# The fourth piece of the modulation rows on VectorE, and the first unit of pointwise 1 between the transposes of x

**Profile.** How to read it: one execution, slowest core, us unless ns; L and a number is a source line. 1 busy time by engine, 2 the same in 40 slices (tenths; PEclk the granted TensorE clock), 3 DMA queues, 4 the chain that set the end, 5 groups by cost and what they waited for, 6 DMA issues and landing times.

```text
span 1762.3 us, 25737 instructions
## 1 busy us (share of the span) xinstructions
PE 1663.2 (94%) x8031; PEld 1369.1 (78%) x8032; DVE 994.0 (56%) x1269; ACT 639.1 (36%) x926; POOL 302.6 (17%) x465
## 2 busy tenths in 40 slices
PE   6999999999996899999469999999999999999997
PEld 3588888988886687887358888888887888888885
DVE  1445455566668777773765763836585845362322
ACT  2511172222314765662313632525254623241100
POOL 0000010121111010111011322322233322222121
PEclk9999999999998899998569999999999999999998
DMA  8655434345547244332355594666668664422110
GB/s 311 237 202 173 173 112 102 94 101 126 98 104 203 81 154 143 108 108 74 153 181 205 194 351 140 229 227 216 246 219 314 237 263 179 138 83 78 60 60 24
DMA packets 141255, 286.39 MB, mean 163 GB/s; under 512 B 13920, under 2 KB 73360, under 8 KB 141200
## 3 DMA queue, kind: packets, MB, share of 16 engines
q1 hardware_dynamic: 111040, 187.07, 32.8%
q0 software_dynamic: 30160, 98.59, 16.3%
HBM read 235.27 MB, written 58.20 MB: 167 GB/s over the span
## 4 chain that ended last, share of the span: by engine, by line
PE 44%; DVE 3%; DMA 2%; issue 2%; DVEq 0%; ACT 0%; POOL 0%; POOLq 0%
PE bank L1405 13%; PE bank L1407 13%; PE bank L1406 13%; PE bank L1400 2%; PE bank L1465 1%; PE bank L1429 1%; DMA acc<-out_dram,aidx 1%; DMA out_dram<-acc,sidx 1%; DMA xg<-h_scratch,idx 0%; DVE wi_l L1265 0%; DVE acc L1574 0%; DVE xT_l L1551 0%; DMA rb<-in_router_bias_dram 0%; DVE ysb L1571 0%; DVE hid L1564 0%
## 5 line engine op out<-in xcount | busy, mean ns | idle before, releaser
L1405 PE MATMUL bank<-wi_h,xT_h 128*128 128x512 f32 x752 | 298.7, 397 | 6.7 <-issue 5.0
L1407 PE MATMUL bank<-wi_h,xT_l 128*128 128x512 f32 x752 | 294.4, 391 | 0.0
L1406 PE MATMUL bank<-wi_l,xT_h 128*128 128x512 f32 x752 | 293.8, 391 | 0.0
L511 PE MATMUL bank<-hT_h,w_h 128*128 128x512 f32 x512 | 203.8, 398 | 0.0
L513 PE MATMUL bank<-hT_h,w_l 128*128 128x512 f32 x512 | 199.5, 390 | 0.0
L512 PE MATMUL bank<-hT_l,w_h 128*128 128x512 f32 x512 | 199.5, 390 | 0.0
L1564 DVE SCALAR_TENSOR_TENSOR hid<-gate,w_slot,bank 128x512 f32<-128x512 f32 x47 | 35.1, 746 | 242.7 <-ACT gate L1493 242.7
L1405 PEld LDWEIGHTS bank<-wi_h,xT_h 128*128 128x128 f32 x752 | 141.9, 189 | 36.0 <-issue 7.9
L1407 PEld LDWEIGHTS bank<-wi_h,xT_l 128*128 128x128 f32 x752 | 141.8, 189 | 30.6
L1406 PEld LDWEIGHTS bank<-wi_l,xT_h 128*128 128x128 f32 x752 | 142.1, 189 | 28.5
L1265 DVE TENSOR_TENSOR wi_l<-wi,wi_h 128x1024 fp32r<-128x1024 f32 x128 | 150.8, 1222 | 11.4 <-ACT wi_h L1283 3.9
(11 more groups left out here) (248 smaller groups left out, 2977.7 us busy)
## 6 DMA issues: line engine op xcount, KB each, us to landing
wi<-in_moe_w_in_dram SPq DMA_DIRECT2D x128, 512.0 KB, 6.1
wo<-in_moe_w_out_dram SPq DMA_DIRECT2D x64, 512.0 KB, 5.6
w1r<-in_conv_w_pw_dram SPq DMA_DIRECT2D x32, 512.0 KB, 4.3
ada<-in_w_ada_dram SPq DMA_DIRECT2D x7, 2048.0 KB, 11.1
uv<-in_w_ada_dram SPq DMA_DIRECT2D x5, 2048.0 KB, 8.3
u_scratch<-misc POOLq DMA_DIRECT2D x32, 256.0 KB, 2.6
uv<-u_scratch SPq DMA_DIRECT2D x64, 128.0 KB, 4.6
out_dram<-uv POOLq DMA_DIRECT2D x16, 512.0 KB, 5.2
```

The source lines that it names most:

```text
L511: pe.matmul(ps, a_h, b_h, start=first, stop=False)
L1405: pe.matmul(ps, a_h, b_h, start=first, stop=False)
L1406: pe.matmul(ps, a_h, b_l, start=False, stop=False)
L1407: return pe.matmul(ps, a_l, b_h, start=False, stop=last)
```

**Old kernel.**

- median of 3 runs: 1767.51 us (1761.4 to 1768.2)
- the profiled execution: 1764.12 us, span 1762.3 us
- TensorE busy: 1663.2 us, 94% of the span
- VectorE busy: 994.0 us, 56%
- ScalarE busy: 639.1 us, 36%
- DMA: 286.39 MB, mean 163 GB/s
- TensorE busy from 0 to 55 us: 37.53 us
- TensorE busy from 55 to 84 us: 27.70 us
- one multiplication of `gemv` (median): 752 ns

**Task.**

```python
mods = silu(c) @ w_ada + b_ada                      # (1, 6*D)
sh1, sc1, g1, sh2, sc2, g2 = split(mods, 6)
h = rms_norm(x, norm_mix_g) * (1 + sc1) + sh1
a, g = split(h @ w_pw1 + b_pw1, 2)                  # pointwise 1
u = a * sigmoid(g)
u = causal_depthwise_conv(u, w_dw, width 31) + b_dw
y = silu(layer_norm(u)) @ w_pw2 + b_pw2             # pointwise 2
x = x + g1 * y
h = rms_norm(x, norm_ffn_g) * (1 + sc2) + sh2
x = x + g2 * grouped_moe(h)                         # 16 experts, top 2
```

**Modification.** Piece 3 of the modulation rows (the fourth) is loaded before the first two pieces of w1, in two halves of k, with the first half on a semaphore of its own. VectorE multiplies it (`gemv`), and `fold_mods` takes the place of TensorE's `mods(3)`. VectorE's splits `w1_lo(0)` and `w1_lo(1)` move from ahead of the fourth row to behind the splits of h for k = 0 and k = 5. TensorE transposes x for k = 0 and 1 ahead of pointwise 1, and for k + 2 within its first unit. ScalarE scales x ahead of its copies of w1. The counts of `consts` take in one semaphore that is dropped.

```diff
@@ -245,6 +245,12 @@
                     j = MODS[n]
                     if n >= 4:
                         sp.wait_ge(mods_row, n - 1 if n >= 6 else n - 3)
+                    if n == 3:
+                        half_k = w_ada[0].rearrange("(k p) n -> p k n", p=P)[:, :, j * H:(j + 1) * H]
+                        sp.dma_start(ada_slice(n)[:, 0:4, :], half_k[:, 0:4, :]).then_inc(ada3_half, 16)
+                        sp.dma_start(ada_slice(n)[:, 4:KD, :], half_k[:, 4:KD, :]).then_inc(ada_in[3], 16)
+                        sp.dma_start(bada_row(n), b_ada[:, j * H:(j + 1) * H].to_broadcast([P, H])).then_inc(ada_in[3], 16)
+                        return
                     sp.dma_start(ada_slice(n), w_ada[0].rearrange("(k p) n -> p k n", p=P)[:, :, j * H:(j + 1) * H]).then_inc(ada_ready(n)[0], 16)
                     sp.dma_start(bada_row(n), b_ada[:, j * H:(j + 1) * H].to_broadcast([P, H])).then_inc(ada_ready(n)[0], 16)
 
@@ -338,9 +344,9 @@
                     load_ada(sp, 1)
                     load_x(sp, 0)
                     load_ada(sp, 2)
+                    load_ada(sp, 3)
                     load_w1(sp, 0)
                     load_w1(sp, 1)
-                    load_ada(sp, 3)
                     load_w1(sp, 2)
                     load_w1(sp, 3)
                     sp.dma_start(rw[:], router_w.rearrange("(k p) e -> p k e", p=P)).then_inc(side_in, 16)
@@ -501,9 +507,13 @@
                         last = pe.matmul(ps[:], csil_bc[:, k, :], ada_slice(n)[:, k, :], start=(k == 0), stop=(k == KD - 1))
                     last.then_inc(mods_full, 1)
 
+                def parts_to(n):
+
+                    return 1 if n < 6 else n - 4
+
                 def fold_mods(pe, n):
 
-                    pe.wait_ge(part_step, KD * (n - 5))
+                    pe.wait_ge(part_step, KD * parts_to(n))
                     pe.wait_ge(mods_row, n - 1)
                     pe.matmul(ps_z[n % 2][:], ones_mean[:], part, start=True, stop=True).then_inc(mods_full, 1)
 
@@ -519,6 +529,8 @@
                     if j >= 2:
                         pe.wait_ge(glu_done if value else sig_done, j - 1)
                     for k in range(KD):
+                        if j == 0 and value == 0 and k + 2 < KD:
+                            transpose_x(pe, 0, k + 2)
                         if C % KD == 0 and not value:
                             pe.wait_ge(hl_done, KD * (2 * (C // KD) + s_b) + k + 1)
                         if with_x is not None and k % 2:
@@ -599,21 +611,21 @@
 
                 @block.tensor
                 def _(pe):
-                    pe.wait_ge(consts, 1)
+                    pe.wait_ge(consts, 2)
                     pe.wait_ge(vec_in, 80)
                     pe.transpose(ps_t[0][:, 0:6 * KD], vec_rows[:], ident[0:6 * KD, 0:6 * KD]).then_inc(vec_full, 1)
                     pe.wait_ge(vec_done, 2)
                     for n in range(3):
                         mods(pe, n)
                     for n in range(4):
-                        if n == 2:
-                            mods(pe, 3)
+                        if n == 3:
+                            fold_mods(pe, 3)
                         pe.wait_ge(mods_row, n + 1)
                         for k in range(4):
                             at_k = (4 * (n % 2) + k) * P
                             last = pe.transpose((ps_g + ps_a)[n][:, k * P:(k + 1) * P], mod_rows[n // 2][:, at_k:at_k + P], ident[:])
                         last.then_inc(row_t, 1)
-                    for k in range(KD):
+                    for k in range(2):
                         transpose_x(pe, 0, k)
                     pe.wait_ge(cols_done, 4)
                     for C in range(KD):
@@ -763,10 +775,10 @@
                     act.wait_ge(vec_done, 1)
                     act.activation(csil[:], vec[:, V_C:V_C + KD], ACT.Silu).then_inc(csil_done, 1)
                     square_x(act, 0)
+                    for i in range(TT):
+                        scale_x(act, 0, i)
                     w1_hi(act, 0)
                     w1_hi(act, 1)
-                    for i in range(TT):
-                        scale_x(act, 0, i)
                     act.wait_ge(cols_done, 5)
                     for k in range(KD):
                         modulate_h(act, 0, k)
@@ -861,12 +873,17 @@
                 def gemv(dve, n, k0, k1):
                     for k in range(k0, k1):
                         if k == 0:
-                            dve.wait_ge(*ada_ready(n))
-                            dve.wait_ge(mods_full, n)
-                            dve.tensor_scalar(part, ada[n % 2][:, 0, :], csil_d[:, 0:1], None, ALU.mult).then_inc(part_step, 1)
+                            if n == 3:
+                                dve.wait_ge(ada3_half, 16)
+                            else:
+                                dve.wait_ge(*ada_ready(n))
+                                dve.wait_ge(mods_full, n)
+                            dve.tensor_scalar(part, ada_slice(n)[:, 0, :], csil_d[:, 0:1], None, ALU.mult).then_inc(part_step, 1)
                         else:
-                            dve.wait_ge(part_step, KD * (n - 6) + k)
-                            dve.scalar_tensor_tensor(out=part, in0=ada[n % 2][:, k, :], scalar=csil_d[:, k:k + 1], in1=part,
+                            if n == 3 and k == 4:
+                                dve.wait_ge(*ada_ready(3))
+                            dve.wait_ge(part_step, KD * (parts_to(n) - 1) + k)
+                            dve.scalar_tensor_tensor(out=part, in0=ada_slice(n)[:, k, :], scalar=csil_d[:, k:k + 1], in1=part,
                                                      op0=ALU.mult, op1=ALU.add).then_inc(part_step, 1)
 
                 def split_h(dve, b, k):
@@ -1031,9 +1048,8 @@
                     mods_to_row(dve, 1)
                     mods_to_row(dve, 2)
                     for n in range(4):
-                        if n == 2:
-                            w1_lo(dve, 0)
-                            w1_lo(dve, 1)
+                        if n == 3:
+                            gemv(dve, 3, 0, KD)
                             mods_to_row(dve, 3)
                         dve.wait_ge(row_t, n + 1)
                         dve.tensor_copy(cols[:, 4 * n:4 * n + 4],
@@ -1043,6 +1059,8 @@
                                              op0=ALU.add, op1=ALU.mult).then_inc(cols_done, 1)
                     for k in range(KD):
                         split_h(dve, 0, k)
+                        if k in (0, 5):
+                            w1_lo(dve, k // 5)
                     for C in range(KD):
                         w1_lo(dve, 2 * C + 2)
                         if 1 <= C < KD - 1:
```

More of the change, by code:

```diff
@@ L180, in kernel_program @@
                 MODS = (0, 1, 2, 3, 4, 5, 8, 9, 6, 7, 10, 11)
-                consts, ident0 = fs("consts"), fs("ident0")
+                consts, ada3_half = fs("consts"), fs("ada3_half")
                 vec_in, side_in = fs("vec_in"), fs("side_in")
@@ L449, in _ @@
                 def _(pool):
-                    pool.memset(ident[:], 0.0).then_inc(ident0, 1)
-                    pool.wait_ge(ident0, 1)
+                    pool.memset(ident[:], 0.0).then_inc(consts, 1)
+                    pool.wait_ge(consts, 1)
                     pool.affine_select(out=ident[:], in_=ident[:], compare_op=ALU.not_equal, fill=1.0, base=0,
@@ L456, in _ @@
                     pool.memset(hl_f32, 0.0).then_inc(consts, 1)
-                    pool.wait_ge(consts, 4)
+                    pool.wait_ge(consts, 5)
                     pool.memset(hl_f32[0:1, :], 1.0).then_inc(consts, 1)
                     pool.memset(hl_f32[LO:LO + 1, :], 1.0).then_inc(consts, 1)
-                    pool.wait_ge(consts, 6)
+                    pool.wait_ge(consts, 7)
                     rstd_of_x(pool, 0)
@@ L1022, in _ @@
                     dve.wait_ge(ones_done, 1)
-                    dve.wait_ge(consts, 6)
+                    dve.wait_ge(consts, 7)
                     dve.tensor_copy(ones_hl[:], hl_f32).then_inc(ones_done, 1)
```

**Outcome.** The kernel now needs 1.2% more time.

The changed kernel took 1785.1 us (median of 3 runs, 1781.1 to 1786.42) against 1767.51 us: a ratio of 1.0118, with a 95% interval of 1.0091 to 1.0146. It is slower, by 17.6 us on the medians and by some 21 us by the ratio (0.0118 of 1767.51), and above the forecast range of 1765 to 1779 us.

The account below looks back on a forecast made before the run. TensorE is nearly always busy from 84 us, so the start of block 1 decides; transfers held behind VectorE's splits make it 6.4 us late. Nothing takes that back: +6 us, 1772 us, range 1765 to 1779.

Parts of the forecast that it names:

- the held queue: SyncE's loads: the fourth w1 piece waits for VectorE's second split, near 57.4 us, with small rows, piece 4 and x behind.
- the wait for piece 4: TensorE ahead of piece 4's product: piece 4 of the modulation rows lands near 68, so TensorE waits some 2.5 us.
- the late x: Block 1's input: x follows near 73.4, scaling starts at 76.1, first transpose near 80.4 instead of 74.03, 6.4 us late.
- an unchanged remainder of the kernel: After block 1's first product, which slips likewise from 84.03: nothing behind it takes the delay back, so +6 us in sum.
- From the release to x: Load queue after the second split: 3.3 MB at about 400 GB/s plus start-up bring piece 4 near 68, x near 73.4.
- the scales of x come 1.3 us sooner: Before the first units: VectorE's eight multiplications start near 38.2, about 6 us; scales come near 46.8 instead of 48.07.
- the first two units of pointwise 1 end near 65.7, as before: First unit starts near 50 instead of 54.69 but VectorE limits it: ends near 60.2, its value unit near 65.7; gain spent.

**Why the prediction was right and where it was wrong.**

**The main cause.** The change made the kernel 17.6 us slower (1785.1 against 1767.51 us) because VectorE's two splits of the first w1 pieces moved behind the work on h. SyncE's load of the fourth w1 piece waits for the second split, and the 2 MB of piece 4 of the modulation rows and x of block 1 stand behind it in the same program. The queue was free at 61.19 us; the DMA engines moved 21 GB/s from 55 to 62 us. The last quarter of x landed near 81.3 us, and block 1's first product started at 100.53 instead of 84.03. With only the w1 loads put behind piece 4 the kernel took 1768.35 us against 1765.22 for the old one (median of 22 runs), a ratio of 1.0020 (0.9995 to 1.0045); with only the splits put back ahead of VectorE's multiplications of piece 3 it took 1768.08 us; and the splits moved alone in the old kernel took it to 1777.26 us, 12.0 us more.

**The mechanism was forecast, and its size was not.** The prediction named the held queue, the wait for piece 4, the late x and an unchanged remainder of the kernel, and said +6 us, 1772 us, at most 1779. The step that failed is its arrival time of x. It had x at 73.4 and block 1's first transpose at 80.4; x was there near 81.3, and the transpose came at 88.46. With it the first product, forecast to slip by 6.4 us, slipped by 16.5. Of the 10.1 us between them, 8.1 lie ahead of that transpose and 2.07 behind it.

- *The release of the queue was forecast for 57.4 us, when the second split of w1 would end.* The split ended near 60.8 and the queue was free at 61.19, 3.8 us later. The scales of x (shift and scale of its norm, in `cols`) came at 48.5 and not at 46.8, VectorE then waited 0.98 and 0.86 us for ScalarE's next h, and TensorE's transposes that feed ScalarE were slow.
- *From the release to x the forecast had 16.0 us, at about 400 GB/s.* It took 20.1, 4.1 more. Of these some 2.5 lie ahead of piece 4, forecast near 68: its bias row, 256 KB issued behind it, ended the wait for it at 74.27, 13.1 us after the release where 10.6 were forecast. The small loads ahead of it put its issue at 63.98, and the queue moved 299 and 322 GB/s in the two windows up to 74 us; only from 74 on did it reach 397. The rest was lost between piece 4 and x, 7.0 us where 5.4 were forecast; piece 5's 2 MB, issued right behind x at 67.11, may have shared the engines with it, which no run shows.
- *What the waits do to TensorE's clock was left out altogether.* After the wait for x the work up to block 1's first product took 12.07 us instead of 10.00: 2.07 us, which count in full. After the wait of 4.86 us for piece 4, its product took 9.48 us instead of 7.03, but these 2.45 us cost nothing here, since TensorE then waited 4.71 us for x. The granted clock is 0.75 from 74 to 84 us and 0.50 from 88 to 92, where both were 1.00 before. With the w1 loads put behind piece 4 there is no wait ahead of its product, and it takes 7.03 us again. The Trainium skill's page "TensorE: Matmul & The Clock Gate" (Part 1) says that a monitor of TensorE's recent activity sets its clock to 1.2 or 2.4 GHz. By that rule the low clock belongs to the idle stretch and not to the product, and the trace agrees, with 9.48 us behind a wait and 7.03 us without.

The wait for piece 4 was forecast at 2.5 us and took 4.86. It cost nothing of its own either: it ended at 74.27, and ScalarE finished scaling x at 88.20.

**That the scales of x come 1.3 us sooner failed, too.** Eight multiplications on VectorE ran from 38.05 to 44.11 us, as forecast. But TensorE sat idle for 6.22 us meanwhile, and fell to a granted clock of 0.50: the fold took 2.07 us, four transposes 1.11 instead of 0.66, and eight transposes of x 1.91 instead of 1.04. The scales were there at 48.5 us, against 48.1 before. With piece 3 left on TensorE and loaded as early as in the change, they came at 46.5. So taking a product of 7 us off TensorE delayed the row that waited for it by 2 us, and the early load was what gained. Two orders were left untried. TensorE's program had nothing between the third row and the fold, though x was scaled by 30.3 us and its first two transposes could have stood there. And VectorE idled for 6.90 us ahead of the third row at 36.53, though the first half of piece 3 had landed near 32.0.

**That the first two units of pointwise 1 end near 65.7, as before,** missed by 3.7 us: 69.41. Some 2 us of it are the later scales; with piece 3 back on TensorE VectorE's gate step behind the two units started at 67.36, in the changed kernel at 69.53, and before at 65.99. The remaining 1.4 us stood there although the scales came 1.6 us sooner than before; they go with the splits and the transposes in the first unit, and with the splits moved alone in the old kernel that step started at 67.44. In the changed kernel these 3.7 us are hidden behind the wait for x. They show once piece 4 goes early: with the w1 loads put behind it the gate step is 3.3 us late (69.30), block 1 starts 3.3 us late, and the kernel took 3.1 us more on the medians, which the interval does not tell from no change.

**What held.** That nothing later takes the delay back: the start of block 1 is 16.5 us late in the changed kernel, 3.3 with the w1 loads behind piece 4, 2.7 with the splits put back, 15.1 with piece 3 back on TensorE and 11.6 with the splits moved alone, and the medians are 17.6 (over 1767.51), 3.1, 2.9, 16.8 and 12.0 us (over 1765.22) up. The profiled execution of the changed kernel has a span 21.0 us longer, 4.5 more than by the start of block 1. Behind that start TensorE waits 6.3 us instead of 4.5 for the low half of u, and idles 6.6 instead of 5.0 at the experts' first product. With the w1 loads put behind piece 4 it was 6.0 and 6.1 us, so the late start does not explain them, and their cause is open. The old kernel's own 22 runs lie 18 us apart, the fastest (1755.03 us) at a mean granted clock of 0.967 and the slowest (1773.13) at 0.957.

**What to carry to other kernels.**

Where one queue issues all loads, list for every operation that is moved later which load waits for it, and then everything that stands behind that load: here 2.4 us of VectorE's work, the two splits of w1, moved later by 12 to 18 us, cost 12 us by itself. A load whose buffer has long been free belongs ahead of one that has to wait. When a forecast contains a new wait of some microseconds on TensorE, add what the clock takes from the work behind it, here 2.07 us on 10.00, but only where no later wait hides it, as it hid the 2.45 us on piece 4. Of several late transfers follow the one that is needed last: x, and not piece 4, set the start of block 1. And taking work off the busiest engine gains nothing where it then waits for the result.

**What the runs showed of the hardware that was not expected.**

- Behind a TensorE wait of 4.86 us for a load the work took a third longer: 16 instructions took 9.48 us instead of 7.03. With the splits moved alone, and with piece 3 back on TensorE, the same work took 10.03 and 9.42 us behind waits of 3.62 and 6.33 us. The longer wait did not cost more. In 88 to 92 us of the changed kernel the granted clock was 0.50 (1.2 GHz).
- After a wait of 1.29 us the clock did not fall: with the w1 loads put behind piece 4 it is 1.00 from 74 to 84 us.
- The broadcast bias row of 256 KB ended the wait for piece 4, though it was issued 0.48 us behind the 2 MB it belongs to. Piece 4 itself landed 8.5 us after its issue at 63.98, and its bias row 9.8 us after its own at 64.46, 1.8 us later. In the old kernel it was 8.2 and 9.7 us.
